# Value projections with 512 moving weight columns, one accumulation group per half of the tokens

**Trace summary.** How to read it: one execution, slowest core, us unless ns; L and a number is a source line. 1 busy time by engine, 2 the same in 40 slices (tenths; PEclk the granted TensorE clock), 3 DMA queues, 4 the chain that set the end, 5 groups by cost and what they waited for, 6 DMA issues and landing times.

```text
span 2115.7 us, 38813 instructions
## 1 busy us (share of the span) xinstructions
PE 1981.6 (94%) x17143; PEld 1259.4 (60%) x17143; DVE 601.3 (28%) x1071; ACT 450.6 (21%) x632; POOL 86.2 (4%) x37
## 2 busy tenths in 40 slices
PE   9989987778878999999999999999999999999998
PEld 9888543433334998999999864433343433343343
DVE  4862311111112763544475630000000010000011
ACT  4621111110112443433365320000000000000011
POOL 5420000000001000000100000000000000000000
PEclk9999988987897999999999999999999999999999
DMA  8241899999999441455633249999999999999996
GB/s 324 96 191 47 344 423 423 424 425 425 423 424 384 152 144 37 160 180 187 231 139 141 120 176 350 382 419 419 417 419 406 385 419 419 418 419 410 402 397 247
DMA packets 134767, 653.11 MB, mean 309 GB/s; under 512 B 9824, under 2 KB 32480, under 8 KB 89440
## 3 DMA queue, kind: packets, MB, share of 16 engines
q1 hardware_dynamic: 134624, 650.95, 77.2%
HBM read 649.87 MB, written 1.05 MB: 308 GB/s over the span
## 4 chain that ended last, share of the span: by engine, by line
PE 75%; DMA 16%; DVE 5%; ACT 2%; issue 1%; SPq 0%; DVEq 0%; ACTq 0%
PE psum L1971 18%; DMA ring<-in_w_gate 15%; PE psum L2034 8%; PE psum L1977 6%; PE psum L556 5%; PE psum L557 5%; PE psum L558 5%; PE psum L1676 4%; PE psum L729 3%; PE psum L2039 3%; PE psum L2306 1%; PE psum L1998 1%; PE psum L1954 1%; PE psum L590 1%; DVE arena L1179 1%
## 5 line engine op out<-in xcount | busy, mean ns | idle before, releaser
L1971 PE MATMUL psum<-ring,arena 128*32 128x384 f32 (+1 forms) x3584 | 366.4, 539 | 0.6 <-issue 0.6
L558 PE MATMUL psum<-ring_r 128*128 128x256 f32 x944 | 266.9, 283 | 0.0
L1971 PEld LDWEIGHTS psum<-ring,arena 128*32 128x32 f32 x3584 | 116.7, 110 | 214.6 <-issue 213.0
L1676 PE MATMUL psum<-ring,arena 128*32 128x512 f32 x896 | 153.9, 758 | 52.1 <-DMA ring<-in_w_gate 49.4
L2034 PE MATMUL psum<-ring,arena 128*32 128x512 f32 x1600 | 196.5, 593 | 2.3 <-ACT arena L2128 2.3
L558 PEld LDWEIGHTS psum<-ring_r 128*128 128x128 f32 x944 | 180.5, 191 | 0.0
L556 PE MATMUL psum<-ring_r 128*128 128x256 f32 x608 | 176.6, 290 | 0.3 <-DVE ring_r L620 0.3
L557 PE MATMUL psum<-ring_r 128*128 128x256 f32 x608 | 172.7, 284 | 0.0
L2195 DVE TENSOR_TENSOR arena<-arena,psum 128x512 f32<-128x512 f32 (+1 forms) x42 | 23.7, 616 | 512.4 <-PE psum L1977 326.7
L1676 PEld LDWEIGHTS psum<-ring,arena 128*32 128x32 f32 x896 | 38.9, 135 | 160.4 <-issue 158.5
L1977 PE MATMUL psum<-ring,arena 128*32 128x512 f32 (+1 forms) x1120 | 131.4, 539 | 0.0
(11 more groups left out here) (410 smaller groups left out, 2834.4 us busy)
## 6 DMA issues: line engine op xcount, KB each, us to landing
ring<-in_w_gate SPq DMA_DIRECT2D x64, 1024.0 KB, 21.5
ring<-in_moe_w_gate SPq DMA_DIRECT2D x64, 1024.0 KB, 16.4
ring<-in_moe_w_down SPq DMA_DIRECT2D x64, 1024.0 KB, 13.1
ring<-in_w_up SPq DMA_DIRECT2D x48, 1024.0 KB, 24.8
ring<-in_w_down SPq DMA_DIRECT2D x24, 2048.0 KB, 25.8
ring<-in_moe_w_up SPq DMA_DIRECT2D x48, 1024.0 KB, 16.3
ring<-in_moe_w_gate SPq DMA_DIRECT2D x64, 768.0 KB, 13.2
ring<-in_moe_w_up SPq DMA_DIRECT2D x48, 768.0 KB, 13.9
```

What stands on the lines that cost most here:

```text
L558: return nc.tensor.matmul(out, al, bh, start=False, stop=stop, **kw)
L1676: mm = nc.tensor.matmul(bank(0)[s * C:(s + 1) * C, :], q_Xg[:, k * PC + x * C:k * PC + (x + 1) * C], w[s][:, k, :], start=(k == 0), stop=( ...
L1971: mm = nc.tensor.matmul(bank(b0 + j)[n * MORE:(n + 1) * MORE, 0:Q], z_Xg[:, x:x + MORE], w[:, (2 * h + j) * Q:(2 * h + j + 1) * Q], start= ...
```

**Timings so far.**

| | us |
|---|---|
| three timed runs | 2119.45, 2123.65, 2125.45 |
| median | 2123.65 |
| span of the profiled execution, first to last instruction | 2115.7 |
| TensorE busy | 1981.6 (94%) |
| VectorE busy | 601.3 (28%) |
| ScalarE busy | 450.6 (21%) |

**Computes.**

```python
# mixer 2
z = h @ w_in
aq, ak, av, ag, bq, bk, bv, bg, ba = jnp.split(z, np.cumsum(AB_SIZES)[:-1], axis=-1)
...
# mixer 3
q, f, i, g = jnp.split(h @ w_in, 4, axis=-1)
...
o = gated_chunkwise(qh, k, heads(i), log_f)
```

**Patch.** A call of `project_rows` now takes all quarters it was given as one width: 512 columns for `bv`, `hi0` and `hi1`, 256 for each call of `av`. It waits for the low parts of all of them, then works through the first half of the tokens, then the second, and marks the quarters as used behind both.

```diff
-            for half in sorted({q // 2 for q in quarters}):
-
-                pe.wait_ge(*lo_ready(st, name, 2 * half + 1))
-                c = slice(half * 256, (half + 1) * 256)
-                for t in range(NT):
-                    if half == 0:
-                        for wait in free(t):
-                            pe.wait_ge(*wait)
-                    ts = slice(t * P, (t + 1) * P)
-                    for k in range(KC):
-                        mm = three(bank(b0 + t)[:, c], (tok[0][:, k, ts], tok[1][:, k, ts]),
-                                   (w_hi[:, k, c], lo[:, k, c]), k == 0, k == KC - 1)
-                    mm.then_inc(*E[st].step())
-                    if half == 1:
-                        E[st].name(f"{name}_{t}")
-                for q in (2 * half, 2 * half + 1):
-                    E[st].name(f"{name}_q{q}")
+            width = P * len(quarters)
+            c = slice(quarters[0] * P, quarters[0] * P + width)
+            for q in quarters:
+                pe.wait_ge(*lo_ready(st, name, q))
+            for t in range(NT):
+                if quarters[0] == 0:
+                    for wait in free(t):
+                        pe.wait_ge(*wait)
+                out, ts = bank(b0 + t)[:, c], slice(t * P, (t + 1) * P)
+                for k in range(KC):
+                    nc.tensor.matmul(out, tok[0][:, k, ts], w_hi[:, k, c], start=(k == 0), stop=False)
+                    nc.tensor.matmul(out, tok[0][:, k, ts], lo[:, k, c], start=False, stop=False)
+                    mm = nc.tensor.matmul(out, tok[1][:, k, ts], w_hi[:, k, c], start=False, stop=(k == KC - 1))
+                mm.then_inc(*E[st].step())
+                if 3 in quarters:
+                    E[st].name(f"{name}_{t}")
+            for q in quarters:
+                E[st].name(f"{name}_q{q}")
```

**Estimate beforehand.** The prediction took TensorE to bound the kernel where the change acts. Waits of 10.7 us plus 2.1 us behind the projections, less 1.7 us saved, made 11.1 us more: 2135 us, between 2129 and 2142.

**After the run.** Run time went up by 0.86%.

The changed kernel took 2142.11 us (median of 4 runs, 2137.39 to 2142.82); the kernel before took 2124.55 us beside it (4 runs). The ratio is 1.0086, 95% interval 1.0072 to 1.0100: slower, by 17.6 us between the medians, where the prediction had 11 us and a range that ended at 2142.

The account below looks back on a forecast made before the run.

Parts of the forecast that it names:

- TensorE bounds this stretch: At the value projections: TensorE sets the time, each projection being 96 products with no gap, 11.6 us in the one cited.
- nothing behind it absorbs a delay: Stages behind the projections: TensorE holds them too, so the whole 11.1 us stays in the time.
- The length of the waits: Ahead of three projections, TensorE waits for all four low quarters: 4.1, 2.5 and 4.1 us, together 10.7 us.
- The term furthest off: Wait ahead of mixer 3's first-half projection: work before ended just ahead of 1079.93, quarters came at 1082.46, 2.5 us lost.
- The saving by fewer products: In three projections, half as many products of double width save 0.55 us each, 1.7 us in all.
- the other outcome that the prediction named: In the projections, weight loads pace products: 7.3 us saved against 12.8 lost, 2129 us; chance 0.12 for within 0.3%.
- The cost behind the projections: High quarters released only at a projection's end delay the next weights: 0.7 us three times, 2.1 us.
- the price of an idle microsecond: Waits ahead of the three projections cost only their length, 10.7 us; products were reckoned at a granted clock of 1.00.

**Why the prediction was too low: the waits also cost TensorE its clock.**

The prediction said 11.1 us more; it was 17.6 us. The main cause is the wait ahead of the three value projections, with the low clock that follows it. With that wait alone, put into the kernel before with its narrow products, the kernel took 2138.98 us against 2122.29 us, a ratio of 1.0083, against 1.0086 for the whole change; with the 512-column products and the wait moved behind two thirds of them it took 2123.49 us, a ratio of 1.0005.

- That TensorE bounds this stretch and that nothing behind it absorbs a delay was right. By the two traces the end of the projection in mixer 2 is put back by 6.1 us more than the work ahead of its wait, and the two of mixer 3 by 5.2 us each; the rounds of scores behind them keep these delays.
- The length of the waits was right: 10.7 us forecast from the ends of VectorE's subtractions, 4.19 + 2.84 + 4.63 us measured, less the 0.32 us that the third projection had waited before: 11.3 us. The term furthest off is mixer 3's first half, 2.5 us forecast: it was counted from a rounding on ScalarE at 1079.93, while the projection had begun at 1079.73.
- The saving by fewer products was right: 1.7 us forecast. At a granted clock of 1.00 the three projections take 11.0, 11.0 and 10.9 us (in a run whose waits were filled with other products), 32.9 us in all; 96 narrow products took 11.61, 11.52 and 11.61 us, 34.7 us. That is 1.8 us saved. The working was a little loose: 0.121 us less 0.107 us is 0.014 us of own cost for each product and not 0.012, which makes 2.0 us. Products of 512 columns start 0.227 us apart, nearly twice the 0.120 us of the narrow ones, so their weight load (0.191 us) does not pace them. With that the other outcome that the prediction named falls, a time within 0.3% because 48 products paced by their weight load would take 9.2 us.
- The cost behind the projections was a little low: the next weights can be rounded only when the projection has ended, and 0.7 us each was forecast. A wait of 0.77 us was seen; it counts from the end that the profile models for the round of scores. From the start of that round to the next product it is 2.72 us instead of 1.70 us, and from one round to the next 8.55 us instead of 7.54 us: 1.0 us each, 3.0 us in all.
- The step that failed is the price of an idle microsecond. The prediction priced each wait by its length alone: it read a granted clock of 1.00 from the stretches before the change and used it for the time behind a wait too. In the changed kernel TensorE's clock falls to 0.50 (the 1.2 GHz level) after idle stretches of 4.19, 2.84 and 4.63 us, and for 5.2, 5.6 and 3.2 us the 512-column products start 0.43 us apart instead of 0.23 us. The three projections take 13.42 + 13.76 + 12.56 = 39.7 us instead of the 32.9 us at full clock: 6.8 us that the sum did not hold. Filling the waits with products that are thrown away got 7.0 us back (ratio 1.0053 instead of 1.0086).

The sum with what was measured: 11.3 (waits) + 6.8 (clock) + 3.0 (behind) - 1.8 (width) = 19.3 us, within the 15.3 to 21.2 us that the interval of the ratio, 1.0072 to 1.0100, makes of 2124.55 us. Without the clock it is 12.5 us; the run with filled waits measured 0.0053 x 2122.29 = 11.2 us, with an interval from 8.3 to 14.2 us.

The trace of the kernel before held the hint. Its granted clock was 0.89 over the first 700 us, in which TensorE waited 49 us for weights at line 1676, and 1.00 from 714 to 726 us, where it never stopped. Its timeline also has one wait as long as those that the change adds, a little behind the projections:

```profile
1221.08 8.86 PE L729 MATMUL psum<-arena,ring 128*128 128x256 f32 x32 [2.95 <-DVE arena L2538]
```

Behind these 2.95 us of idle time the granted clock was 0.50 from 1222.2 to 1225.5 us, and 1.00 again from 1225.6 us.

The Trainium skill, on the page "TensorE: Matmul & The Clock Gate", section "What's actually happening", says that a gate gives the array 1.2 or 2.4 GHz by how busy the engine has recently been. The trace agrees: 0.50 behind the waits, 1.00 where they were filled. By its section "Wait — 56ns, not 53.3ns?" matmuls of 512 columns start 426.7 ns apart at the lower level; the trace agrees with 0.43 us.

**What to carry to other kernels.**

Merging two groups into one also merges their waits: it starts when the last of its operands is there, and gives its buffers back when its last product is done. Here that cost 14.3 us where half as many instructions saved 1.8 us, and an idle stretch of some microseconds on TensorE has to be priced with the products behind it at half speed, 6.8 us more. Where wide products are wanted, those whose operands are ready can go first: that order brought the ratio to 1.0005.

**What the runs showed of the hardware that was not expected.**

A wait of one length does not always cost the clock. Both executions wait 1.9 us at the same place of the program, a round of scores behind mixer 3's projections that the change does not touch. In the timeline of the kernel before, the 16 products behind this wait take 2.05 us:

```profile
1181.59 2.05 PE L2306 MATMUL psum<-arena 128*128 128x128 f32 x16 [1.88 <-DVE arena L2406]
```

In the timeline of the changed kernel they take 3.53 us:

```profile
1203.38 3.53 PE L2307 MATMUL psum<-arena 128*128 128x128 f32 x16 [1.89 <-DVE arena L2407]
```

Over these products the granted clock was 0.55 (1203.4 to 1206.7 us), against 1.00 in the kernel before. The other traces are divided too. Behind the same wait of 1.89 us the 16 products took 3.44 us in the kernel with the wide products and no early wait, and 2.05 us in the one with filled waits. In the kernel with the wait alone, an earlier round of scores took 3.28 us behind a wait of 1.44 us, at a granted clock of 0.59; in the four other traces it took 2.05 us behind the same wait.

So one profile with a full clock behind a wait does not show that this wait is free of it. It is also a part of why the spans of the two profiled executions lie further apart, 24.1 us, than the medians: 2.2 us arise ahead of the first changed projection, and 2.3 us behind the last one and its delay, 1.4 us of these at this wait. What decides in each execution was not tried.
